# Rotary turns of the second block: partner rows swapped by a VectorE shuffle in place of permutation matmuls

### What does this kernel compute?

```python
def apply_rope(x, cos, sin):
    half = cos.shape[-1]
    r = 2 * half
    c, s = cos[:, :, None, :], sin[:, :, None, :]
    xf = x[..., :r].astype(jnp.float32)
    x1, x2 = xf[..., :half], xf[..., half:]
    rot = jnp.concatenate([x1 * c - x2 * s, x2 * c + x1 * s], -1).astype(x.dtype)
    return jnp.concatenate([rot, x[..., r:]], -1)
```

### What does the change do?

VectorE swaps the partner rows itself with a shuffle inside each group of 32 partitions. The permutation matmuls, their matrices and the second halves of the spreads go. The sign moves into the sine table (the frequencies of the first halves are negated). Constants that are loaded for the second block shrink from 2304 to 1792 columns.

```diff
 P2, P2N = columns([
-    ("caus", 384), ("dil", 1152), ("Rh", 128), ("Ri", 128), ("Rm", 128),
-    ("rep128", 128), ("rep128r", 128), ("tri", 128),
+    ("caus", 384), ("dil", 1152), ("rep128", 128), ("tri", 128),
 ])
...
+def partner(half):
+
+    return [x + half if x < half else x - half if x < 2 * half else x for x in range(32)]
+
+
+PARTNER = (partner(8), partner(4), partner(16))
...
-            def rotated(key, raw, matrix, m):
-                ps = fresh(*key)
-                g.wait_ge(*at("p2"))
-                g.wait_ge(*at(*raw))
-                g.matmul(ps[0:m, :], matrix, raws[RAW[raw[0], raw[2]][0]][0:m, :, :].rearrange("p a b -> p (a b)"), start=True, stop=True) \
-                    .then_inc(*full(*key))
...
-            def doubled(key, r, m, a, b):
+            def four_times(key, r):
...
-                g.matmul(ps[0:m, 0:256], p2(a)[r, :], KX[r, :], start=True, stop=True)
-                g.matmul(ps[0:m, 256:512], p2(b)[r, :], KX[r, :], start=True, stop=True).then_inc(*full(*key))
+                g.matmul(ps[:, 0:256], p2("rep128")[r, :], KX[r, :], start=True, stop=True).then_inc(*full(*key))
...
-            def rotate(dst, src, tmp, ps, tab, *key):
-
-                m, shape = src.shape[0], list(src.shape)
-                sn, cs = [bc(TB[src_rows(src), tab, x, :].rearrange("p (o t) -> p o t", o=1), shape) for x in (1, 0)]
-                v.tensor_tensor(tmp, ps, sn, ALU.mult).then_inc(*out(*key))
-                v.tensor_tensor(dst, src, cs, ALU.mult).then_inc(*out())
+            def turn_rows(dst, src, tmp, tab, rows, *read):
+
+                shape = list(src.shape)
+                cs, sn = [TB[rows, tab, x, :] if len(shape) == 2 else bc(TB[rows, tab, x, :].rearrange("p (o t) -> p o t", o=1), shape) for x in (0, 1)]
+                v.stream_shuffle(tmp, src, PARTNER[tab]).then_inc(*out())
+                shuffled = now("dve")
+                v.tensor_tensor(dst, src, cs, ALU.mult).then_inc(*out(*read))
+                v.wait_ge(*shuffled)
+                v.tensor_tensor(tmp, tmp, sn, ALU.mult).then_inc(*out())
                 settle()
                 return v.tensor_tensor(dst, dst, tmp, ALU.add)
...
-            def rotate_two(step, raw, m, dst, tab, done):
+            def rotate_two(step, raw, dst, tab, done):
                 v.wait_ge(*at("tables"))
-                full(step[0], l, step[1])
-                ps = bank(step[0], l, step[1])[0:m, :].rearrange("p (a b) -> p a b", a=2)
                 v.wait_ge(*at(raw[0], l, raw[1]))
-                rotate(dst, raws[RAW[raw][0]][0:m, :, :], tmps[TMP[step][0]][0:m, :, :], ps, tab, step[0], l, step[1]) \
-                    .then_inc(*out(done, l, step[1]))
-                note("dve", "rot", l, *raw)
+                turn_rows(dst, raws[RAW[raw][0]], tmps[TMP[step][0]], tab, slice(0, 128), "rot", l, *raw).then_inc(*out(done, l, step[1]))
...
-            def spread(key, rows, tab, dst, tmp):
+            def spread(key, tab, dst):
...
-                ps = bank(key, l)
-                v.tensor_tensor(tmp, ps[rows, 256:512], TB[rows, tab, 1, :], ALU.mult).then_inc(*out())
-                v.tensor_tensor(dst, ps[rows, 0:256], TB[rows, tab, 0, :], ALU.mult).then_inc(*out(key, l))
-                settle()
-                return v.tensor_tensor(dst, dst, tmp, ALU.add)
+                return turn_rows(dst, bank(key, l)[:, 0:256], KPT, tab, slice(0, 128), key, l)
...
             def bkr():
                 r = slice(64, 128)
-                full("bkr", l)
+                v.wait_ge(*at("tables"))
                 v.wait_ge(*at("kx", l))
-                v.tensor_tensor(KPT[r, :], bank("bkr", l)[r, 0:256], TB[r, 0, 1, :], ALU.mult).then_inc(*out("bkr", l))
-                v.tensor_tensor(BK[r, :], KX[r, :], TB[r, 0, 0, :], ALU.mult).then_inc(*out())
-                settle()
-                v.tensor_tensor(BK[r, :], BK[r, :], KPT[r, :], ALU.add).then_inc(*out())
+                turn_rows(BK[r, :], KX[r, :], KPT[r, :], 0, r).then_inc(*out())
...
-            v[p0 + at:p0 + at + half] = inv(rd)
+            v[p0 + at:p0 + at + half] = -inv(rd)
```

More of the change, by code:

```diff
@@ L328 @@
     matmul = transpose = activation = tensor_copy = tensor_tensor = tensor_scalar = scalar_tensor_tensor = _any
-    reciprocal = tensor_reduce = memset = max = match_replace = bn_stats = bn_aggr = copy_predicated = tensor_tensor_scan = _any
+    reciprocal = tensor_reduce = memset = max = match_replace = bn_stats = bn_aggr = copy_predicated = tensor_tensor_scan = stream_shuffle = _any
     dma_start = wait_ge = then_inc = _any
@@ L1270, in doubled @@
                 g.wait_ge(*at("kx", l))
-                g.matmul(ps[0:m, 0:256], p2(a)[r, :], KX[r, :], start=True, stop=True)
-                g.matmul(ps[0:m, 256:512], p2(b)[r, :], KX[r, :], start=True, stop=True).then_inc(*full(*key))
+                g.matmul(ps[:, 0:256], p2("rep128")[r, :], KX[r, :], start=True, stop=True).then_inc(*full(*key))
             def kpe():
-                doubled(("kp", l), slice(32, 64), 128, "rep128", "rep128r")
+                four_times(("kp", l), slice(32, 64))
             def kir():
[L1278 to L1284, removed]
+                four_times(("kir", l), slice(0, 32))
             def vm(ti):
@@ L1318, in km @@
                     finished(W["u"][1])
-            def qb(j):
-                rotated(("qb", l, j), ("qr", l, j), p2("Rm"), 128)
             def ca(j):
@@ L1329, in ca @@
                     finished(W["C"][1])
-            def cb(j):
-                rotated(("cb", l, j), ("ca", l, j), p2(("Ri", "Rh")[j]), 128)
             def vc(blk, ti):
@@ L1361, in da @@
                     finished(W["D"][1])
-            def db(j):
-                rotated(("db", l, j), ("da", l, j), p2("Rh"), 128)
             def sc(strand, u):
@@ L1497, in turned_rows @@
                 return ins
-            steps = dict(wa=wa, ws=ws, kx=kx, cq=cq, ckv=ckv, cqsum=cqsum, kvsum=kvsum, kpe=kpe, vm=vm, qr=qr, qa=qa, km=km, qb=qb, ca=ca, cb=cb, kir=kir,
-                         vc=vc, bkr=bkr, ix=ix, da=da, db=db, sc=sc, sm=sm, tr=tr, pv=pv)
+            steps = dict(wa=wa, ws=ws, kx=kx, cq=cq, ckv=ckv, cqsum=cqsum, kvsum=kvsum, kpe=kpe, vm=vm, qr=qr, qa=qa, km=km, ca=ca, kir=kir,
+                         vc=vc, ix=ix, da=da, sc=sc, sm=sm, tr=tr, pv=pv)
             for kind, *arg in MIX2:
@@ L2249, in mixers_dve @@
             sig.stage = f"m{l}"
-            def rotate(dst, src, tmp, ps, tab, *key):
-                m, shape = src.shape[0], list(src.shape)
-                sn, cs = [bc(TB[src_rows(src), tab, x, :].rearrange("p (o t) -> p o t", o=1), shape) for x in (1, 0)]
-                v.tensor_tensor(tmp, ps, sn, ALU.mult).then_inc(*out(*key))
-                v.tensor_tensor(dst, src, cs, ALU.mult).then_inc(*out())
+            def turn_rows(dst, src, tmp, tab, rows, *read):
[6 more added lines that the diff above has]
+                v.tensor_tensor(tmp, tmp, sn, ALU.mult).then_inc(*out())
                 settle()
                 return v.tensor_tensor(dst, dst, tmp, ALU.add)
-            def src_rows(ap):
-                return slice(0, ap.shape[0])
-            def rotate_two(step, raw, m, dst, tab, done):
+            def rotate_two(step, raw, dst, tab, done):
                 v.wait_ge(*at("tables"))
-                full(step[0], l, step[1])
-                ps = bank(step[0], l, step[1])[0:m, :].rearrange("p (a b) -> p a b", a=2)
                 v.wait_ge(*at(raw[0], l, raw[1]))
-                rotate(dst, raws[RAW[raw][0]][0:m, :, :], tmps[TMP[step][0]][0:m, :, :], ps, tab, step[0], l, step[1]) \
-                    .then_inc(*out(done, l, step[1]))
-                note("dve", "rot", l, *raw)
+                turn_rows(dst, raws[RAW[raw][0]], tmps[TMP[step][0]], tab, slice(0, 128), "rot", l, *raw).then_inc(*out(done, l, step[1]))
             def kx():
@@ L2292, in kvn @@
                     .then_inc(*out("ckvn", l))
-            def spread(key, rows, tab, dst, tmp):
+            def spread(key, tab, dst):
                 v.wait_ge(*at("tables"))
                 full(key, l)
-                ps = bank(key, l)
-                v.tensor_tensor(tmp, ps[rows, 256:512], TB[rows, tab, 1, :], ALU.mult).then_inc(*out())
-                v.tensor_tensor(dst, ps[rows, 0:256], TB[rows, tab, 0, :], ALU.mult).then_inc(*out(key, l))
-                settle()
-                return v.tensor_tensor(dst, dst, tmp, ALU.add)
+                return turn_rows(dst, bank(key, l)[:, 0:256], KPT, tab, slice(0, 128), key, l)
             def kpe():
-                spread("kp", slice(0, 128), 2, KR, KPT).then_inc(*out("kp2", l))
+                spread("kp", 2, KR).then_inc(*out("kp2", l))
                 settle()
             def kir():
-                spread("kir", slice(0, 128), 1, KI, KPT).then_inc(*out("kir2", l))
+                spread("kir", 1, KI).then_inc(*out("kir2", l))
+                settle()
             def bkr():
                 r = slice(64, 128)
```

(20 more changed lines are left out.)

### Where does the old version spend its time?

The page is one execution under the profiler, slowest core; times in us unless marked ns, Lnnn a source line. Parts: engine busy times, 40 slices in busy tenths (PEclk is TensorE's granted clock), DMA queues, the critical chain, the costliest instruction groups (busy, mean ns, idle before and its releaser), DMA issues.

```text
span 1570.7 us, 18796 instructions
## 1 busy us (share of the span) xinstructions
PE 1321.7 (84%) x7712; PEld 748.8 (48%) x7712; DVE 468.6 (30%) x1108; ACT 296.2 (19%) x616; POOL 0.2 (0%) x4
## 2 busy tenths in 40 slices
PE   7999999956656656589999999865999999998568
PEld 4565787412312212167767743321577677443214
DVE  5125473101101101013664522110235645221102
ACT  2422212100000000022323312200223233122002
POOL 0000000000000000000000000000000000000000
PEclk9999999988888778799999999987999999999879
DMA  9475288999999999993521499999915224999995
GB/s 401 164 269 214 113 333 366 425 427 427 427 428 428 428 426 428 428 426 157 215 94 68 161 388 381 415 425 421 427 73 214 78 83 161 375 381 412 423 417 214
DMA packets 39534, 492.50 MB, mean 314 GB/s; under 512 B 4368, under 2 KB 4752, under 8 KB 6160
## 3 DMA queue, kind: packets, MB, share of 16 engines
q1 hardware_dynamic: 39296, 491.06, 75.7%
q10 hardware_dynamic: 144, 0.13, 0.0%
HBM read 490.13 MB, written 1.05 MB: 313 GB/s over the span
## 4 chain that ended last, share of the span: by engine, by line
PE 66%; DMA 28%; DVE 4%; issue 1%; ACT 0%; SPq 0%; DVEq 0%
PE PS L661 22%; DMA A<-ring_d 19%; DMA A<-ranked_d 9%; PE PS L1616 7%; PE PS L1026 4%; PE PS L1460 4%; PE PS L1599 4%; PE PS L1643 3%; PE PS L666 3%; PE PS L966 2%; PE PS L1581 2%; PE PS L1684 2%; PE PS L1250 1%; PE PS L733 1%; PE PS L1670 1%
## 5 line engine op out<-in xcount | busy, mean ns | idle before, releaser
L661 PE MATMUL PS<-A 128*128 128x256 f32 (+4 forms) x1552 | 363.1, 391 | 4.4 <-DVE A L2106 1.0
L1026 PE MATMUL PS<-A 128*32 128x512 f32 x1472 | 221.2, 739 | 131.9 <-DMA A<-ring_d 131.6
L661 PEld LDWEIGHTS PS<-A 128*128 128x128 f32 x1552 | 272.6, 193 | 87.6 <-issue 51.6
L1026 PEld LDWEIGHTS PS<-A 128*32 128x32 f32 x1472 | 49.8, 122 | 290.7 <-issue 231.1
L1616 PE MATMUL PS<-A 128*32 128x512 f32 (+1 forms) x768 | 117.7, 700 | 74.1 <-DMA A<-ranked_d 74.1
L1616 PEld LDWEIGHTS PS<-A 128*32 128x32 f32 (+1 forms) x768 | 33.4, 131 | 148.5 <-issue 148.5
L2171 DVE TENSOR_TENSOR A<-A,PS 128x512 f32<-128x512 f32 x8 | 5.5, 688 | 316.8 <-PE PS L1026 316.8
L1643 PE MATMUL PS<-A 128*32 128x512 f32 (+1 forms) x512 | 80.2, 596 | 0.6 <-issue 0.6
L2682 DVE TENSOR_TENSOR A<-A,PS 128x256 f32<-128x256 f32 x22 | 9.3, 421 | 233.0 <-ACT A L3237 233.0
L666 PEld LDWEIGHTS PS<-A 128*128 128x128 f32 (+1 forms) x396 | 46.2, 146 | 47.8 <-issue 26.8
L666 PE MATMUL PS<-A 128*128 128x128 f32 (+1 forms) x396 | 59.7, 283 | 10.8 <-DVE A L2171 7.1
(11 more groups left out here) (405 smaller groups left out, 1312.8 us busy)
## 6 DMA issues: line engine op xcount, KB each, us to landing
A<-ring_d SPq DMA_DIRECT2D x155, 2048.0 KB, 25.5
A<-ranked_d SPq DMA_DIRECT2D x48, 2048.0 KB, 11.8
A<-ranked_d SPq DMA_DIRECT2D x48, 1024.0 KB, 19.5
A<-ring_d SPq DMA_DIRECT2D x2, 1312.0 KB, 28.6
A<-ring_d SPq DMA_DIRECT2D x2, 1280.0 KB, 24.3
A<-p_d SPq DMA_DIRECT2D x1, 1152.0 KB, 31.4
A<-xT_d SPq DMA_DIRECT2D x1, 1024.0 KB, 5.5
A<-cT_d SPq DMA_DIRECT2D x1, 1024.0 KB, 11.9
```

Source lines behind the costliest of these rows:

```text
L661: ins = g.matmul(out, l, r, start=n == 0, stop=n == len(pairs) - 1)
L1026: ins = g.matmul(ps[32 * e:32 * e + 32, :], rows_of(kk, e), wv[4 * (kk % 2) + e], start=kk == 0, stop=kk == 7)
```

### How fast was the old version?

| | |
|---|---|
| median of three runs | 1572.37 us (1569.69 to 1576.8) |
| span of the profiled execution | 1570.7 us |
| TensorE matmul busy | 1321.7 us (84%) |
| TensorE weight load busy | 748.8 us (48%) |
| VectorE busy | 468.6 us (30%) |
| ScalarE busy | 296.2 us (19%) |
| HBM read | 490.13 MB, 313 GB/s over the span |
| chain that ended last | TensorE 66%, DMA 28%, VectorE 4% |

### What was expected?

TensorE was taken to bound the second block's two mixers, as long as VectorE keeps up. 1572.4 less 20.3 (removed matmuls) plus 1.5 (new waits) gave 1553.6 us; predicted 1553.5 us, 8 times in 10 within 1547 to 1563 us.

### Faster or slower?

Run time went down by 0.97%.

The changed kernel takes 1559.84 us (median of four, 1555.93 to 1560.95) against 1573.62 us (median of four, 1569.69 to 1576.8) for the kernel before: 13.8 us less. The ratio is 0.9903, 95% interval 0.9884 to 0.9923, that is 12.1 to 18.3 us less. The profiled execution of the changed kernel spans 1559.2 us, that of the kernel before 1570.7 us.

The account below looks back on a forecast made before the run.

Parts of the forecast that it names:

- The 10.1 us per layer: TensorE in the second block's mixers: nine rotation matmuls 8.7, two spreads' second halves 0.9, shared key's rotation 0.6 us a layer.
- the prediction's 20.3 us: TensorE's removed work in both layers of the second block, taken off the kernel's end in full.
- The smaller constant load: Constants loaded for the second block: may give half a microsecond more, left out of the forecast.
- 7.5 us of shuffles a layer: VectorE in the mixers: nine passes of 0.69 us and three of about 0.42 us, filling its 25.5 us idle.
- 1.5 us in all for new waits: Allowance added to the time for new waits in the crowded turns around the top-k rounds.
- the losing case: VectorE's shuffle takes 2.5 us, needs 18 us more per layer, overruns turns; kernel near 1585 us; slower by over 0.5%: 0.04.
- the turns around the top-k rounds: Crowded VectorE turns in the mixers where the prediction placed its 1.5 us of new waits.
- what follows the mixers should shift with them: After the mixers: experts' weights are called for as TensorE frees slots, so later work moves up too; no size given.
- The sum: Whole kernel: 1572.4 us before, less 20.3 us of TensorE work, plus 1.5 us of new waits, gives 1553.6 us.

### Why was the prediction right, and where its size was off?

**The main cause: TensorE's own work.** The prediction said that TensorE sets the time in the two mixers of the second block, so that the rotation matmuls come off the end. It was right. The kernel became 13.8 us faster (1559.84 us against 1573.62 us), and with the removed matmuls put back, their results unread, and all the shuffles kept on VectorE, it took 1573.29 us against 1576.25 us for the kernel before on that chip, ratio 0.9987 (0.9972 to 1.0001). In the traces the first mixer fell from 189.65 us to 180.65 us, and rose to 188.84 us with the matmuls back; TensorE's busy time in it went from 186.56 to 176.90 us and back to 186.03 us.

**The 10.1 us per layer.** It was added up from the times of the removed matmuls in the chain, 0.86 to 1.10 us for one rotation (twice 10.1 is 20.2 us; the prediction's 20.3 us is a slip of a tenth). The first mixer lost 9.0 us: 0.8 us are waits that the real matmuls had (without one a rotation takes 0.86 us), and 8.2 us are the matmuls less new waits. With the largest new wait taken away the mixer lost 9.6 us (180.03 us in place of 189.65 us). The half microsecond that is left is about what two smaller new waits take: 0.3 us for ScalarE ahead of the second norm's sum, where the second half of a spread had stood, and 0.2 us more than before for VectorE ahead of the scores of a unit of the dilated heads. So the matmuls were priced rightly, and what takes their place on the path is waits. The smaller constant load, which the prediction left out, shows nothing: the first mixer starts at 701.43 us against 701.59 us.

**VectorE keeps up.** The prediction gave 7.5 us of shuffles a layer, hidden in VectorE's waits for the matmuls, and 1.5 us in all for new waits. The shuffles cost 7.9 us a layer (729 ns for 128x512 floats, against 693 ns for the closing addition on the same shape); the losing case, a shuffle of 2.5 us, was far off. The Trainium skill has the shuffle at a single speed for bf16 and float32, close to a float32 product of two tensors ("VectorE: DVE Perf Modes", section "The perf-mode tier table"); the trace agrees, 729 ns against 687 ns. They were hidden nearly whole: with the shuffles left out (and the turns not computed), the first mixer took 180.30 us in the one trace there is, 0.35 us less. But the new waits were not where the prediction looked for them, in the turns around the top-k rounds. The largest is at the mixer's start, where the key-value norm stood behind the index key's turn on VectorE: with the norm put first, both mixers took 180.03 us, 0.6 us less than the changed kernel's first. All new waits together are what the mixers fell short of 10.1 us by, 1.1 us in the first and 1.3 us in the second (in the trace where it had no half-speed stretch): 2.4 us against the 1.5 us allowed.

**The step that failed: "what follows the mixers should shift with them".** The prediction let all that stands behind a mixer move up by what the mixer loses. Of the 20.3 us that were counted for both layers the mixers gave 17.8 us: 9.0 us in the first, and in the second 8.8 us (180.87 us against 189.64 us) in a second trace of the changed kernel, where no half-speed stretch fell into it. The kernel gave 13.8 us (12.1 to 18.3), and 16.2 us (8.7 to 18.0) when it was measured again. In the traces the part between the mixers did not just move up: from the end of the first mixer to the start of the second it took 243.70 us before, and 247.54 and 246.96 us in the two traces of the changed kernel. The sum held the granted clock at 1.00, as the trace of the kernel before shows it around the mixers. In the changed kernel's first trace the clock fell to half at three places, each costing 1.7 us: the experts' first twelve matmul passes, right behind each mixer, took 5.81 us in place of 4.12 us, and sixteen passes inside the second mixer 5.34 us in place of 3.65 us. In the second trace only the first of these came back. That such a loss reaches the end is borne out on the kernel before: with seven of the matmuls that fill TensorE's idle time between mixer and experts taken out, the clock fell there, the twelve passes took 6.09 and 6.51 us, and the kernel took 1577.8 us against 1575.38 us (ratio 1.0017, 1.0002 to 1.0032: just clear of no change). With three such matmuls added to the changed kernel the clock stayed up behind both mixers in the one trace taken, and the kernel took 1556.26 us against 1576.25 us (ratio 0.9882, 0.9854 to 0.991).

**What stays open.** How much of the missing time is the clock cannot be read from the times: the intervals of the changed kernel and of its variants overlap, and those of its gain reach up to the 17.8 us of the mixers, so the times alone do not even show that anything is missing; the traces do. In the pair of traces first compared, the mixers gave 17.8 us without their half-speed stretches and the span 11.5 us; three stretches are 5.1 us, and 1.2 us are left unexplained (2.1 us more between the mixers, less some 0.8 us behind the second and 0.2 us ahead of the first). In the second trace one stretch leaves 16.1 us, and the span fell by 15.8 us. Why the clock fell behind the first mixer in the changed kernel and not in the kernel before is not settled: TensorE's idle spots there are the same, 0.67 and 0.49 us, in both. Behind the second mixer the changed kernel's are 0.90 and 0.49 us in both of its traces, and the clock fell in one and stayed up in the other. So the fall varies between executions of the same program. The Trainium skill says of another change, the rise of the clock early in a kernel, that its point varies between runs of one kernel because the hardware's watch does not start with the kernel ("TensorE: Matmul & The Clock Gate", section "Part 1: The HAM clock gate"); no run here tests that reason, for the rise or for the fall.

### What carries over to other kernels?

Where one engine is busy for ten of every ten microseconds, as TensorE is here, work taken off it was worth nearly its time in the chain, and an engine with idle time that ended on that very work took it over nearly free: 7.9 us of shuffles cost 0.35 us of the path. Look for the new wait not only where the receiving engine is fullest; here it stood where that engine has a short serial run ahead of something the bounding engine needs, and one step moved there brought 0.6 us a layer. And look at the granted clock behind each serial seam before and after: idle spots that were followed by full speed in one kernel were followed by half speed in the other, and part of a gain can go to such passes.

### What was not expected of the hardware?

One idle spot of under a microsecond was followed by half-speed passes in one layer and by none in the other, in one execution: after a wait of 0.7 us for VectorE in the changed kernel's second mixer the granted clock was 0.50 (1275 to 1277 us) and the sixteen passes that followed took 5.34 us; after the same wait in its first mixer they took 3.65 us. The same holds between mixer and experts when the key-value norm is put first on VectorE: the idle spots are 0.66 and 0.49 us behind both mixers of that execution, and the twelve passes took 5.80 us behind the first and 4.12 us behind the second. The changed kernel's executions range from 1555.93 to 1564.32 us over both measurements.
